# Neighbourhood attention and the chunked recurrence, moved from a stretch of their own to fixed points inside the projections

## The diff under test

The input projection's 14 slots are reordered: queries, keys and values of the attention first, then the recurrence's keys, values, queries and output gate. Each unit gets two points, one in its middle and one at its end, 56 points in a layer; at each, TensorE, VectorE and ScalarE run their `mixer_point`. Attention units start at points 14 onwards, one per point (scores of unit k, transposes of unit k-2, values of two units at every second point); the keys' transposes are at points 35 to 37, the chunk states at 38 to 42, recurrence units at 44 to 52, the layer norm behind them in two halves. The 512-token accumulators now alternate between banks 0 and 1, the context has the single bank 2, and a unit runs its 8 wide matmuls before the 8 of the context. Scores, turned probabilities and outputs of the attention have fewer buffers (one score bank pair for two, two SBUF score tiles for three), and values are multiplied per quarter of the queries (128 columns at a time), where before a whole head pair was done at once. The output gate's sigmoid becomes a tanh with the half folded in. The 32 later modulation tiles of layer 0 are split: 6 ahead of the gates, 4 behind them, the others one per point from 14. The arithmetic of each unit stays as it is, bodies that only moved (`na_extremes`, `na_normalise`, `unit_scores`, `unit_weights`, `unit_finish`, `rope`) are not shown, nor are the deleted loops, which stand in the kernel above.

```diff
-MOD_RING = 5
+MOD_RING = 3
...
+        PTX = region(15408, 2, 1024)
+        SX = [region(17456, 2, 512), wx[:, 0:1024].rearrange("p (i c) -> p i c", i=2)]
...
+        NA_FIRST, KEYS_TURN, STATES, UNITS_FROM = 14, (35, 36, 37), (38, 39, 41, 42), 44
...
+        def acc(u, n=512):
+            return bank(u % 2, n)
+        def acc_ctx(u):
+            return bank(2, CTX)
+        def rotation(pt):
+            return {27: 0, 29: 1, 31: 2, 33: 3, 42: 4, 44: 5, 46: 6, 48: 7}.get(pt)
...
+        NA_COLUMNS = [[(0, P, 0)], [(0, 64, 16), (64, 64, 40)], [(0, P, 24)], [(0, P, 48)]]
...
-            def project(rhs_x, rhs_c=None, groups=(8,), normed=None, after=None):
-                u0, k0 = w.unit, 0
-                for g, nk in enumerate(groups):
-                    r = wait_slot()
-                    for f in range(2):
-                        w.unit = u0 + f
-                        if g == 0:
-                            wait_acc()
-                        b = 2 * (w.unit % 2)
-                        for k in range(nk):
-                            first, last = k0 + k == 0, g == len(groups) - 1 and k == nk - 1
-                            lhsT = slot_cols(r, k, f * P, P)
-                            if normed is not None and f == 0:
-                                pe.wait_ge(h_ready, normed + k + 1)
-                            mm = pe.matmul(bank(b), lhsT, rhs_x(k0 + k), start=first, stop=last)
-                            if rhs_c is not None:
-                                mm = pe.matmul(bank(b + 1, CTX), lhsT, rhs_c(k0 + k), start=first, stop=last)
-                        mm.then_inc(half_done, 1)
-                        if after is not None:
-                            after(f)
-                    k0 += nk
-                    w.slot += 1
-                w.unit = u0 + 2
+            def wait_ctx():
+                if w.unit:
+                    pe.wait_ge(acc_free[(w.unit - 1) % 2], (w.unit + 1) // 2)
+            def project(rhs_x, rhs_c=None, normed=None, after=None, middle=None):
+                r = wait_slot()
+                for f in range(2):
+                    wait_acc()
+                    for k in range(8):
+                        if normed is not None and f == 0:
+                            pe.wait_ge(h_ready, normed + k + 1)
+                        mm = pe.matmul(acc(w.unit), slot_cols(r, k, f * P, P), rhs_x(k), start=k == 0, stop=k == 7)
+                        if k == (3 if rhs_c is None else 5) and middle is not None:
+                            middle(f)
+                    if rhs_c is not None:
+                        wait_ctx()
+                        for k in range(8):
+                            mm = pe.matmul(acc_ctx(w.unit), slot_cols(r, k, f * P, P), rhs_c(k), start=k == 0, stop=k == 7)
+                    mm.then_inc(half_done, 1)
+                    w.unit += 1
+                    if after is not None:
+                        after(f)
+                w.slot += 1
...
+            def na_scores(l, u):
+                (p, q), u0 = na_units(l)[u], NA0[l]
+                if u == 0:
+                    pe.wait_ge(gates_Ts, l + 1)
+                    pe.wait_ge(kv_copied, 11 * l + 4)
+                else:
+                    pe.wait_ge(nMax, 2 * (u0 + u))
+                if u % 2 == 0:
+                    par, n = block_unit(l, (1, 4)[p // 2], p % 2)
+                    pe.wait_ge(acc_free[par], n)
...
+            def na_turn(l, u):
+                q, u0 = na_units(l)[u][1], NA0[l]
+                if u:
+                    pe.wait_ge(nPTs, u0 + u)
+                for i in range(2):
+                    pe.wait_ge(nN, 2 * (u0 + u) + i + 1)
+                    for c in range(4):
+                        at = 2560 + (i * 4 + c) * P
+                        keys = c * P if q != "c" else (c % 2) * CTX + (c // 2) * P
+                        mm = pe.transpose(psum[:, at:at + P], SX[u % 2][:, i, keys:keys + P], ident)
+                mm.then_inc(nPT, 1)
+            def na_values(l, u):
+                (p, q), u0 = na_units(l)[u], NA0[l]
+                pe.wait_ge(nPTs, u0 + u + 1)
+                if u and u % 2 == 0:
+                    pe.wait_ge(nY, u0 + u)
+                out = 3584 + 256 * (u % 2)
+                if q == "c":
+                    parts = [(c, 2 * c, 0, CTX) for c in range(CT)]
+                else:
+                    parts = [(t, 2 + t, 0, P) for t in range(CT)]
+                    parts += [(CT + k0 // P + c, c, to, n) for to, _, n, k0 in NA_PARTS[q] for c in range(2)]
+                for x, (t, c, to, n) in enumerate(parts):
                     for i in range(2):
+                        h, at = 2 * p + i, (4 * i + c) * P + to
+                        mm = pe.matmul(psum[64 * i:64 * i + 64, out + to:out + to + n], VN[:, t, h * HD:(h + 1) * HD],
+                                       PTX[:, u % 2, at:at + n], start=(x == 0), stop=(x == len(parts) - 1), skip_group_check=True)
+                mm.then_inc(nO, 1)
+            def mixer_point(l, pt):
+                k, n, u = pt - NA_FIRST, len(na_units(l)), pt - UNITS_FROM
+                if pt in (11, 12):
+                    value_turn(l, pt - 11, 0)
+                    value_turn(l, pt - 11, 1)
+                if pt == 13:
+                    gates_turn(l)
+                if pt in (23, 25):
+                    pe.wait_ge(nY, NA0[l] + k - 3)
+                    value_turn(l, (pt - 19) // 2, 0)
+                if rotation(pt) is not None:
+                    if rotation(pt) < 4:
+                        pe.wait_ge(nY, NA0[l] + min(k - 3, n))
+                    rope(l, rotation(pt))
+                if k % 2 == 0 and 4 <= k <= n + 2:
+                    if pt in (24, 26):
+                        pe.wait_ge(kv_copied, 11 * l + (pt - 20) // 2 * 2 + 2)
+                    if rotation(pt - 1) is not None:
+                        pe.wait_ge(rope_done, 8 * l + rotation(pt - 1) + 1)
+                    na_values(l, k - 4)
+                    na_values(l, k - 3)
+                if 0 <= k - 2 < n:
+                    na_turn(l, k - 2)
+                if 0 <= k < n:
+                    na_scores(l, k)
+                if pt in (23, 25):
+                    value_turn(l, (pt - 19) // 2, 1)
+                if pt in KEYS_TURN:
+                    key_turn(l, pt - KEYS_TURN[0])
+                if pt in STATES:
+                    state_parts(l, STATES.index(pt))
+                if 1 <= u <= 8:
+                    unit_outputs(l, u - 1)
+                if 0 <= u < 8:
+                    unit_scores(l, u)
...
-                    project(xq, cq if need_c else None, normed=16 * l if s == 0 else None, after=between)
+                for s in range(14):
+                    def middle(f, s=s):
+                        mixer_point(l, 4 * s + 2 * f)
+                    def after(f, s=s):
+                        mixer_point(l, 4 * s + 2 * f + 1)
+                    if s in (8, 9, 12, 13):
+                        project_tokens(lambda k, t: H[:, k, t * P:(t + 1) * P], ctx_on or s < 10, after, middle)
+                    else:
+                        need_c = ctx_on or s not in (0, 3, 10, 11)
+                        project(xq, cq if need_c else None, 16 * l if s == 0 else None, after, middle)
-                for s in range(6):
-                    def between(f, s=s):
-                        j = 2 * s + f
-                        if j < 2:
-                            rope(l, 2 * j + 4)
-                            rope(l, 2 * j + 5)
-                        elif j == 2:
-                            key_turn(l, 0)
-                            key_turn(l, 1)
-                        elif j == 3:
-                            key_turn(l, 2)
-                        elif j < 8:
-                            state_parts(l, j - 4)
-                        if 5 <= j < 9:
-                            value_turn(l, j - 5)
-                    if s in (2, 3):
-                        project(xq, cq, after=between)
-                    else:
-                        project_tokens(lambda k, t: H[:, k, t * P:(t + 1) * P], ctx_on or s < 2, after=between)
+                turn_y([lambda t, i=i: HS[:, i, t, :] for i in range(4)], ctx_on,
+                       lambda i: pe.wait_ge(hs_ready, 2 * l + i // 2 + 1))
-                mlstm(l)
-                na_attention(l)
-                pe.wait_ge(hs_ready, l + 1)
-                turn_y([lambda t, i=i: HS[:, i, t, :] for i in range(4)],
-                       ctx_on)
-                for p in range(2):
-                    pe.wait_ge(acc_free[p], w.unit // 2)
+                pe.wait_ge(nY, NA0[l + 1])
...
+            def late_modulation(pt):
+                if pt == NA_FIRST:
+                    dve.wait_ge(gates_T, 1)
+                done = 10 + sum(rotation(x) is None for x in range(NA_FIRST, pt))
+                if pt in (36, 37):
+                    ring_tiles(0, done + pt - 36, 2, mod_junk[1])
```

(270 more changed lines are left out.)

712 lines of the change are left out of this document (260 added, 452 removed).

## The program it belongs to

```python
for l in range(DEPTH):                       # DEPTH = 2
    need_ctx = l < DEPTH - 1                 # layer 1 makes no context output
    h = rmsnorm(x, norm1_g[l]) * (1.0 + sc1) + sh1
    hc = rmsnorm(xc, norm1_g[l]) * (1.0 + sc1c) + sh1c
    y, yc = token_mixers(h @ w_in[l], hc @ w_in[l], ...)
    x = x + g1 * (y @ w_out[l])
    x = x + g2 * sq_relu_mlp(rmsnorm(x, ...) * (1.0 + sc2) + sh2, w_mlp1[l], w_mlp2[l])
    ...                                      # the same for xc where need_ctx
# token_mixers: 7 parts of 512 columns (qm km vm om | qn kn vn) and 32 gate columns
#   recurrence (8 heads of 64): h_t from a state per chunk and from the scores within the chunk,
#     both directions, then layer norm per head, times sigmoid(om)
#   neighbourhood attention (8 heads of 64): softmax over 8x16 neighbours of the 8x64 grid and the context
```

## Baseline

| | |
|---|---|
| median of 3 executions | 3594.4 us |
| the profiled execution, its own time | 3589.44 us |
| its span in the trace | 3587.3 us |
| mean granted TensorE clock (1 is full speed) | 0.965 |
| TensorE matmuls, busy | 3414.6 us (95%) |
| VectorE / ScalarE / GpSimd busy | 1931.6 / 690.2 / 959.6 us |

### One profiled run, no edit

How to read it: one execution, slowest core, us unless ns; L and a number is a source line. 1 busy time by engine, 2 the same in 40 slices (tenths; PEclk the granted TensorE clock), 3 DMA queues, 4 the chain that set the end, 5 groups by cost and what they waited for, 6 DMA issues and landing times. The chain is left out here.

```text
span 3587.3 us, 38162 instructions
## 1 busy us (share of the span) xinstructions
PE 3414.6 (95%) x14824; PEld 2468.4 (69%) x14824; DVE 1931.6 (54%) x3428; ACT 690.2 (19%) x1456; POOL 959.6 (27%) x768
## 2 busy tenths in 40 slices
PE   5999979999999999988999999999999999999999
PEld 4567955555555556766788874788886545688887
DVE  5841386767665531177655466754535345665542
ACT  2111352101001111143211115111101113311110
POOL 0102313223333100133344410344431010134442
PEclk9999679999999999969999999999999999999999
DMA  5432311233331111231222221122222221022222
GB/s 234 137 108 74 112 39 42 99 115 114 115 104 58 65 59 52 65 100 46 73 83 89 88 82 65 64 94 83 84 92 94 76 79 40 13 71 94 83 86 91
DMA packets 56915, 301.58 MB, mean 84 GB/s; under 512 B 6720, under 2 KB 6848, under 8 KB 30624
## 3 DMA queue, kind: packets, MB, share of 16 engines
q1 hardware_dynamic: 45216, 260.87, 21.6%
q0 software_dynamic: 6528, 18.75, 1.7%
q10 hardware_dynamic: 4992, 19.53, 1.5%
HBM read 294.27 MB, written 2.88 MB: 83 GB/s over the span
## 5 line engine op out<-in xcount | busy, mean ns | idle before, releaser
L627 PE MATMUL psum<-H,ring 128*128 128x512 f32 x1312 | 618.0, 599 | 13.4 <-ACT H L1301 11.5
L652 PE MATMUL psum<-big,scratch 128*128 128x256 f32 (+1 forms) x2240 | 605.6, 426 | 0.0
L2411 POOL TENSOR_TENSOR scratch<-ring 128x512 f32<-128x512 f32 (+1 forms) x148 | 187.4, 1266 | 1526.0 <-PE psum L652 1203.1
L652 PEld LDWEIGHTS psum<-big,scratch 128*128 128x128 f32 x2240 | 425.6, 190 | 163.7
L652 PE MATMUL psum<-H,scratch 128*128 128x256 f32 (+1 forms) x1856 | 435.8, 389 | 4.0 <-ACT cb L1230 2.4
L652 PE MATMUL psum<-big,ring 128*128 128x256 f32 (+1 forms) x1520 | 405.6, 419 | 13.7 <-DVE big L1907 4.9
L627 PEld LDWEIGHTS psum<-H,ring 128*128 128x128 f32 x1312 | 249.8, 192 | 222.3 <-issue 205.2
L652 PEld LDWEIGHTS psum<-H,scratch 128*128 128x128 f32 x1856 | 350.6, 190 | 74.2 <-ACT cb L1230 8.2
L652 PE MATMUL psum<-H,ring 128*128 128x256 f32 (+1 forms) x1408 | 376.3, 412 | 9.6 <-ACT H L1301 4.2
L652 PEld LDWEIGHTS psum<-big,ring 128*128 128x128 f32 x1520 | 288.3, 190 | 116.6 <-DVE big L1907 6.5
L652 PEld LDWEIGHTS psum<-H,ring 128*128 128x128 f32 x1408 | 273.2, 195 | 85.4 <-issue 9.8
(11 more groups left out here) (351 smaller groups left out, 4217.9 us busy)
## 6 DMA issues: line engine op xcount, KB each, us to landing
ring<-in_wall SPq DMA_DIRECT2D x202, 1024.0 KB, 5.0
big<-in_wada SPq DMA_DIRECT2D x48, 512.0 KB, 3.6
big<-in_wada POOLq DMA_DIRECT2D x32, 512.0 KB, 4.8
big<-in_wada ACTq DMA_DIRECT2D x4, 2048.0 KB, 19.9
scratch<-in_rpb ACTq DMA_DIRECT2D x16, 512.0 KB, 4.0
H<-negd SPq DMA_DIRECT2D x5, 768.0 KB, 9.9
X<-in_xin SPq DMA_DIRECT2D x4, 768.0 KB, 12.0
H<-negd SPq DMA_DIRECT2D x5, 512.0 KB, 8.4
```

What stands on the lines that cost most here:

```text
L627: mm = pe.matmul(bank(b), lhsT, rhs_x(k0 + k), start=first, stop=last)
L652: mm = pe.matmul(fast_bank(st, q, b), lhsT, rhs(k), start=start and k == 0, stop=k == kt - 1, skip_group_check=True)
L2411: pool.tensor_tensor(s1, a21, a22, ALU.add).then_inc(combo_own, 1)
```

## Timing with the edit

New time over old: 0.9746, so faster.

The kernel takes 3501.4 us (median of 4, 3500.4 to 3504.1) where the kernel before takes 3594.2: a ratio of 0.9746, 95% interval 0.9729 to 0.9763, or 93 us less. The forecast was 3519 us, range 3465 to 3560.

A forecast was written before the change was run, and what follows sets the result against it. TensorE, running in order, was taken to bound the kernel: 135 us to be had (62 idle, 73 clock), less 60 us not coming back, leaves 75; 3594 - 75 = 3519 us, range 3465 to 3560.

The forecast's parts named there:

- What there was to win: TensorE in both layers' recurrence and attention: 62 us idle and 73 us lost to low clock, 135 us to be had.
- The clock stays near full: Recurrence and attention: dense projection matmuls mixed into sparse work keep TensorE's clock up; 73 us were lost to low clock.
- 0.8 us of waiting at 36 attention points, 29 us: Attention: TensorE waits for VectorE's minima and normalisations, about 3.3 us per point against 2 to 2.6 us of projection.
- The projection between two points: Half a unit of projection, taken as 8 matmuls, some 2 to 2.6 us on TensorE.
- 19 us in the recurrence, from VectorE's queue: Recurrence: one unit's finish and the next's weights share VectorE's queue, perhaps 1.2 us too long at 16 units.
- The gates' earlier turn: The gates come a few units earlier and may hold TensorE for 5 us.
- Values in quarters: Attention values multiplied per quarter of the queries take more matmuls on TensorE, some 7 us.
- 53 us of new waiting: TensorE's forecast waits: 29 us at attention points, 19 us in the recurrence, 5 us for the gates.

## Review

### Why the prediction was right, and which of its sizes were off

The main cause: TensorE, which runs in order and sets the end, no longer runs the sparse work of the recurrence and the attention by itself. Inside the two mixers it loses 60 us less to a low clock and 35 us less to idle time, and does 11 us more work; together 84 of the 85 us between the two profiled spans. With the recurrence's units put back into one stretch the kernel took 3537.2 us instead of 3501.4, with its clock loss up from 14.7 to 61.6 us and no more idle time. With both parts in stretches, and all else of the change kept, it took 3669.2 us, more than the 3592.7 of the kernel before beside it. So the rest of the change (order of slots, banks, fewer buffers, tanh) gives nothing without the spreading; as a whole it even costs 76 us unless projections lie between the units. In that run TensorE waits 33 us for rotations that share a PSUM bank with the attention's outputs; what the parts of the change cost or give singly stays open.

- What there was to win, set at 62 us of idle time and 73 of clock: in slices of 10 us over both layers it was 63.8 and 75.1. This step held.
- "The clock stays near full" as dense matmuls come between sparse ones: held for 60 of the 75 us. It is a cause of its own, not a sign of idleness. Before, from 400 to 440 us, TensorE showed 40.00 busy us of 40 at a granted clock of 0.50, that is at 1.2 of its 2.4 GHz. With 98 us of useless dense matmuls put into the recurrence run in one stretch, the kernel became only 29 us slower (3537.2 to 3566.0), and the same 24 small matmuls went from 5.39 to 2.89 us. The Trainium skill, TensorE: Matmul & The Clock Gate, section "What's actually happening", has two states of the clock, 1.2 and 2.4 GHz, with the throttled one as the default that activity releases. The two levels agree with this trace (0.50 and 1.00); in those 40.00 us TensorE stayed at the lower one though its row shows no gap. The 14.7 us that remain lie behind gaps: in layer 0 one unit waits 5.95 us for the queries that GpSimd weighs, and the next 24 small matmuls take 5.38 us again.
- The step that failed: "0.8 us of waiting at 36 attention points, 29 us". Measured are 3.6 us, three waits behind a rotation, and none for VectorE's minima or normalisations. Their sizes were right (0.42, 0.48 and 0.49 us, unchanged), and a unit takes VectorE 3.0 to 3.5 us. The projection between two points was mis-sized: I took 8 instructions and 2 to 2.6 us for half a unit, but its 8 calls are 16 instructions. A unit with the context takes 7.03 + 3.62 = 10.6 us, so about 5 us lie between most points (3.6 us in the shorter units), and VectorE's 3.0 to 3.5 us vanish behind them. Where a rotation adds 2 us to VectorE's work they do not always: those are the three waits.
- "19 us in the recurrence, from VectorE's queue": this step failed in its cause as well. TensorE waited 5.9 + 6.3 us, once in each layer, and for the queries that GpSimd weighs. GpSimd itself had been idle for 33.1 and 26.9 us before, until a transfer had brought the weights of the next unit, to which it adds masks first. Whether weighing the queries ahead of those masks ends the wait was not run. The gates' earlier turn, set at 5 us, shows no wait at all. The layer norm's end ahead of the last transposes, which I had not listed, waits 2.6 + 4.9 us.
- Values in quarters, and the other small matmuls, set at 7 us: the mixers' work at full clock is 11.3 us larger. Kernels with the same matmuls differ by up to 8 us in this account, so it neither confirms nor corrects the 7.

The forecast gain was 75 us and the measured one 93. Of the 53 us of new waiting that were forecast most was not there: 29.0 us of idle time remain in all, so 35 us came back where 9 were counted on. The clock gave back 60 us where 73 were counted on. The two misses partly cancel, which is luck, and the first is the larger. Together with the added work they make 84 us for the two profiled executions; nearly all the rest of the 93 is that these lie 8 us closer together than the medians.

The Trainium skill, Perfetto Trace Analysis, section "Optimization Strategy", says that where the most contended engine changes between regimes, interleaving the regimes may help. This case agrees for the attention, where before the change VectorE was busier than TensorE (96.8 against 90.9 of 120 us in layer 0) and TensorE waited for it; the whole change took the kernel from 3594.2 to 3501.4 us. In the recurrence TensorE was the busiest engine already (75.4 of 80 us), and what interleaving gave there was clock.

### What to carry to other kernels

Read busy time together with the granted clock: a stretch of small matmuls that shows TensorE busy without a gap can run at half speed, and it is worth putting between dense ones even where there is no idle time to fill. Between two fixed points, the time of the dense work has to cover the round trip through the other engines; take it from the timeline's durations (here about 5 us against 3.0 to 3.5), not from a count of calls. Work that is spread got by with fewer buffers here; run in one stretch with them, the attention made the kernel 131 us slower than spread.

### What was not expected of the hardware

- A float32 matmul call of 512 columns appears as two instructions of 0.44 us each: 8 calls are "x16" in 7.03 us.
- The clock fell without a long gap. With the recurrence's units put back into one stretch, TensorE came out of dense projections at 1.00, ran small matmuls from 408 us on with one wait of 1.26 us among them, and was at 0.50 from 415.4 us, still in the first unit. It stayed there through the second unit without a gap on its row: 24 small matmuls took 5.38 us, against 2.89 at full clock.
- A single gap was followed by slow matmuls, and so cost more than its length. The changed kernel in layer 0, timeline of TensorE behind the longest wait, and the next but one unit:

```profile
437.00 2.83 PE L915 MATMUL psum<-big,scratch 64*128 64x65 f32 x24 [5.95 <-POOL scratch L2551]
439.76 5.38 PE L922 MATMUL psum<-big 128*128 128x65 f32 x24
445.07 1.65 PE L899 MATMUL psum<-big 64*128 64x128 f32 x12
446.65 4.89 PE L749 MATMUL psum<-ring,H 128*128 128x256 f32 x16
...
463.31 1.56 PE L915 MATMUL psum<-big,wx 64*128 64x65 f32 x24
464.79 2.89 PE L922 MATMUL psum<-big,scratch 128*128 128x65 f32 x24
467.62 0.94 PE L899 MATMUL psum<-big 64*128 64x128 f32 x12
468.49 3.72 PE L749 MATMUL psum<-ring,H 128*128 128x256 f32 x16
```

The same four groups take 14.75 us behind the wait and 9.11 later. The granted clock was 1.00 up to the gap and 0.50 right behind it, so the 5.95 us wait cost 5.6 us more in clock. In layer 1 a wait of 6.32 us was followed by the same: 11.96 us for four groups that take 7.54 later.
